# Waits carried by the operation itself in the feed-forward stages of an eight-core encoder kernel

## What was changed

`Line` gets a second method, `on`, that puts a wait on an instruction already made instead of into the stream ahead of it. In `gu` and `dn` the wait for the bank moves from ahead of the block product to its first matmul; the waits for weights and operands stay instructions of their own and now come ahead of it. On ScalarE (`snap`, `silu`) and VectorE (`addb`, `mul`, `mul4`, `acc`) the last wait moves onto the operation. In `snap` the order of two waits is thereby exchanged. The work, its order on each engine and all buffers stay.

```
+    def on(self, op, event, key):
+        v = event.value[key] if self.counted else event.value.get(key, 0)
+        if v > self.seen.get(id(event), 0):
+            self.seen[id(event)] = v
+            op._wait_ge(event.sem, v)
+        return op
...
-        def gu(st, g, p, b, first):
+        def gu(st, g, p, b, first, free=None):
...
             for kk in range(4):
                 op = mm(ps[:, b, :], lhsT=w[kk], rhs=B.hTs[:, hp, kk, :], start=first and kk == 0, stop=kk == 3,
                         skip_group_check=not first)
+                if kk == 0 and free is not None:
+                    pe.on(op, *free)
             op.then_inc(*E.gu.up((l, st, p, g)))
 
-        def dn(st, p, i, b, first):
+        def dn(st, p, i, b, first, free):
...
+                if j == 0:
+                    pe.on(op, *free)
             op.then_inc(*E.dn.up((l, st, p, i)))
...
                     if g >= 2:
-                        if GL[g - 2][0] == 0:
-                            pe.wait_ge(E.silu, (l, st, g - 2, "x4"))
-                        else:
-                            pe.wait_ge(E.mul, (l, st, g - 2, "x4"))
+                        free = (E.silu if GL[g - 2][0] == 0 else E.mul), (l, st, g - 2, "x4")
...
-                    gu(st, g, "P1", A, True)
+                    gu(st, g, "P1", A, True, free)
                 if m >= 0:
                     Am, Cm = m % 2, 4 + m % 2
-                    pe.wait_ge(E.snap, (l, st, m, "x2"))
-                    gu(st, m, "P7", Am, False)
+                    gu(st, m, "P7", Am, False, (E.snap, (l, st, m, "x2")))
...
         def snap(st, g, what, after):
-            act.wait_ge(E.gu, (l, st, after, g))
             free(st, g, what)
-            activation(out=X[:, XSLOT[g, what], :], in_=ps[:, g % 2, :], func=AF.Copy
-                       ).then_inc(*E.snap.up((l, st, g, what)))
+            op = activation(out=X[:, XSLOT[g, what], :], in_=ps[:, g % 2, :], func=AF.Copy
+                            ).then_inc(*E.snap.up((l, st, g, what)))
+            act.on(op, E.gu, (l, st, after, g))
...
             dve.wait_ge(E.snap, (l, st, g, what))
-            dve.wait_ge(E.gu, (l, st, after, g))
-            tensor_tensor(out=x, in0=x, in1=ps[:, b, :], op=ALU.add).then_inc(*E.addb.up((l, st, g, what)))
+            op = tensor_tensor(out=x, in0=x, in1=ps[:, b, :], op=ALU.add).then_inc(*E.addb.up((l, st, g, what)))
+            dve.on(op, E.gu, (l, st, after, g))
...
             dve.wait_ge(E.silu, (l, st, GATE_OF[g], "x4"))
-            dve.wait_ge(E.gu, (l, st, "P4", g))
-            tensor_tensor(out=G[:, GP[1], jp, :], in0=X[:, XSLOT[GATE_OF[g], "x4"], :], in1=ps[:, g % 2, :],
-                          op=ALU.mult).then_inc(*E.mul.up((l, st, g, "x4")))
+            op = tensor_tensor(out=G[:, GP[1], jp, :], in0=X[:, XSLOT[GATE_OF[g], "x4"], :], in1=ps[:, g % 2, :],
+                               op=ALU.mult).then_inc(*E.mul.up((l, st, g, "x4")))
+            dve.on(op, E.gu, (l, st, "P4", g))
```

More of the change, by code:

```diff
@@ L1324, in ffn @@
                     if g >= 2:
-                        if GL[g - 2][0] == 0:
-                            pe.wait_ge(E.silu, (l, st, g - 2, "x4"))
-                        else:
-                            pe.wait_ge(E.mul, (l, st, g - 2, "x4"))
+                        free = (E.silu if GL[g - 2][0] == 0 else E.mul), (l, st, g - 2, "x4")
                     elif st == 0:
-                        pe.wait_ge(E.opj, (l, 31))
+                        free = E.opj, (l, 31)
                     else:
-                        pe.wait_ge(E.acc, (l, st - 1, "P4", g))
@@ L1333, in ffn @@
-                    gu(st, g, "P1", A, True)
+                        free = E.acc, (l, st - 1, "P4", g)
+                    gu(st, g, "P1", A, True, free)
                 if m >= 0:
                     Am, Cm = m % 2, 4 + m % 2
-                    pe.wait_ge(E.snap, (l, st, m, "x2"))
-                    gu(st, m, "P7", Am, False)
+                    gu(st, m, "P7", Am, False, (E.snap, (l, st, m, "x2")))
                 if g < NJ:
                     if g >= 2:
-                        pe.wait_ge(E.addb, (l, st, g - 2, "x1"))
-                    elif st > 0:
-                        pe.wait_ge(E.acc, (l, st - 1, "P4", 2 + g))
@@ L1343, in ffn @@
-                    gu(st, g, "P2", Bb, True)
-                    pe.wait_ge(E.snap, (l, st, g, "x1"))
-                    gu(st, g, "P6", A, False)
+                        free = E.addb, (l, st, g - 2, "x1")
+                    else:
+                        free = (E.acc, (l, st - 1, "P4", 2 + g)) if st > 0 else None
+                    gu(st, g, "P2", Bb, True, free)
+                    gu(st, g, "P6", A, False, (E.snap, (l, st, g, "x1")))
                 if m >= 0:
-                    pe.wait_ge(E.snap, (l, st, m, "x3"))
@@ L1348, in ffn @@
-                    gu(st, m, "P4", Am, False)
+                    gu(st, m, "P4", Am, False, (E.snap, (l, st, m, "x3")))
                 if g < NJ:
                     if g >= 2:
[L1351 to L1354, removed]
+                        free = E.addb, (l, st, g - 2, "x2")
+                    else:
+                        free = (E.acc, (l, st - 1, "P3", 2 + g)) if st > 0 else None
@@ L1355, in ffn @@
+                    gu(st, g, "P5", C, True, free)
                 if m >= 0:
-                    pe.wait_ge(E.addb, (l, st, m, "x3"))
-                    gu(st, m, "P3", Cm, False)
+                    gu(st, m, "P3", Cm, False, (E.addb, (l, st, m, "x3")))
             n = 0
@@ L1370, in ffn @@
             for i in range(4):
[L1371 to L1377, removed]
+                free = ((E.silu, (l, st, 20, "x4")), (E.mul, (l, st, 21, "x4")), (E.addb, (l, st, 20, "x1")),
+                        (E.addb, (l, st, 21, "x1")))[i]
+                dn(st, "P1", i, i, True, free)
                 between()
             for i in range(4):
[L1380 to L1384, removed]
+                dn(st, "P2", i, 4 + i % 2, True,
+                   (E.addb, (l, st, 20 + i, "x2")) if i < 2 else (E.acc, (l, st, "P2", i - 2)))
                 between()
             for i in range(4):
-                pe.wait_ge(E.acc, (l, st, "P1", i))
-                dn(st, "P6", i, i, False)
+                dn(st, "P6", i, i, False, (E.acc, (l, st, "P1", i)))
                 between()
             for i in range(4):
-                pe.wait_ge(E.acc, (l, st, "P6", i))
-                dn(st, "P7", i, i, False)
+                dn(st, "P7", i, i, False, (E.acc, (l, st, "P6", i)))
                 between()
@@ L1395, in ffn @@
                 for i in (i0, i0 + 1):
[L1396 to L1400, removed]
+                    dn(st, "P5", i, 4 + i % 2, True,
+                       (E.acc, (l, st, "P2", i + 2)) if i < 2 else (E.acc, (l, st, "P3", i - 2)))
                     between()
                 for i in (i0, i0 + 1):
-                    pe.wait_ge(E.acc, (l, st, "P5", i))
-                    dn(st, "P3", i, 4 + i % 2, False)
+                    dn(st, "P3", i, 4 + i % 2, False, (E.acc, (l, st, "P5", i)))
                     between()
             for i in range(4):
-                pe.wait_ge(E.acc, (l, st, "P7", i))
-                dn(st, "P4", i, i, False)
+                dn(st, "P4", i, i, False, (E.acc, (l, st, "P7", i)))
                 between()
@@ L1742, in snap @@
         def snap(st, g, what, after):
-            act.wait_ge(E.gu, (l, st, after, g))
             free(st, g, what)
-            activation(out=X[:, XSLOT[g, what], :], in_=ps[:, g % 2, :], func=AF.Copy
-                       ).then_inc(*E.snap.up((l, st, g, what)))
+            op = activation(out=X[:, XSLOT[g, what], :], in_=ps[:, g % 2, :], func=AF.Copy
+                            ).then_inc(*E.snap.up((l, st, g, what)))
+            act.on(op, E.gu, (l, st, after, g))
         def silu(st, g, what):
             x = X[:, XSLOT[g, what], :]
-            act.wait_ge(E.addb, (l, st, g, what))
-            activation(out=x, in_=x, func=AF.Silu).then_inc(*E.silu.up((l, st, g, what)))
+            op = activation(out=x, in_=x, func=AF.Silu).then_inc(*E.silu.up((l, st, g, what)))
+            act.on(op, E.addb, (l, st, g, what))
         def silu4(st, g):
@@ L2195, in mul @@
             dve.wait_ge(E.silu, (l, st, GATE_OF[g], what))
-            dve.wait_ge(E.addb, (l, st, g, what))
-            tensor_tensor(out=G[:, GP[pos], jp, :], in0=X[:, XSLOT[g, what], :], in1=X[:, XSLOT[GATE_OF[g], what], :],
+            op = tensor_tensor(out=G[:, GP[pos], jp, :], in0=X[:, XSLOT[g, what], :], in1=X[:, XSLOT[GATE_OF[g], what], :],
                           op=ALU.mult).then_inc(*E.mul.up((l, st, g, what)))
+            dve.on(op, E.addb, (l, st, g, what))
         def mul4(st, g):
@@ L2219, in acc @@
                 dve.wait_ge(E.acc, (l, st, SAME_ROWS[p], i))
-            dve.wait_ge(E.dn, (l, st, p, i))
-            tensor_tensor(out=X[:, v, :], in0=X[:, v, :], in1=ps[:, b, :], op=ALU.add
```

(4 more changed lines are left out.)

## The computation

```
def swiglu(h, w_gate, w_up, w_down):
    return (jax.nn.silu(h @ w_gate) * (h @ w_up)) @ w_down

def reference(x, ...):                      # x: (8, 4096, 1024) float32, D_FF = 2816
    for l in range(2):
        h = rmsnorm(x, mix_norm_g[l])
        if l % 2 == 0:
            x = x + even_mixer(h, ...)      # convolution and pooling mixers
        else:
            x = x + odd_mixer(h, ...)       # Fourier and spatial-gating mixers
        h = rmsnorm(x, ffn_norm_g[l])
        x = x + swiglu(h, ffn_w_gate[l], ffn_w_up[l], ffn_w_down[l])
    return rmsnorm(x, final_norm_g)
```

## Where the time went without the edit

| | |
|---|---|
| median of 3 runs | 2717.86 us (2717.36 to 2721.17) |
| profiled execution | 2712.65 us, span of its slowest core (core 1) 2710.9 us |
| spans of the 8 cores | 2665.1 to 2710.9 us |
| mean granted TensorE clock of core 1 | 0.961 of full speed |
| busy: PE / PEld / DVE / ACT / POOL | 2419.4 / 1135.1 / 1692.1 / 1002.0 / 583.7 us |
| chain that ended last | PE 63%, DVE 13%, DMA 9%, issue 7%, POOL 4% |

### One profiled run, no edit

The page is one execution under the profiler, slowest core; times in us unless marked ns, Lnnn a source line. Parts: engine busy times, 40 slices in busy tenths (PEclk is TensorE's granted clock), DMA queues, the critical chain, the costliest instruction groups (busy, mean ns, idle before and its releaser), DMA issues.

```text
span 2710.9 us, 39624 instructions; the slowest of 8 cores (2665.1 to 2710.9 us)
## 1 busy us (share of the span) xinstructions
PE 2419.4 (89%) x12232; PEld 1135.1 (42%) x12232; DVE 1692.1 (62%) x2765; ACT 1002.0 (37%) x1836; POOL 583.7 (22%) x826
## 2 busy tenths in 40 slices
PE   4995768788989999999999989979899999999998
PEld 2442533333434444444444437433344444444443
DVE  2488763577557656647637887357756755666664
ACT  3551740334134224324426535024324423533431
POOL 3344000422022032012027980023200001001001
PEclk9997889899999999999999999989999999999999
DMA  7995399996777687587598643888665565456344
GB/s 177 203 185 97 85 240 309 230 219 165 251 208 238 220 236 243 188 260 224 191 267 193 166 126 110 285 273 154 155 249 198 189 219 200 162 212 234 137 168 187
DMA packets 236075, 545.74 MB, mean 201 GB/s; under 512 B 26464, under 2 KB 154720, under 8 KB 228320
## 3 DMA queue, kind: packets, MB, share of 16 engines
q1 hardware_dynamic: 164624, 495.46, 55.6%
q0 software_dynamic: 71248, 47.76, 13.4%
HBM read 450.65 MB, written 140.25 MB: 218 GB/s over the span
## 4 chain that ended last, share of the span: by engine, by line
PE 63%; DVE 13%; DMA 9%; issue 7%; POOL 4%; SPq 1%; ACT 1%; DVEq 0%; POOLq 0%; ACTq 0%
PE ps L1299 28%; PE ps L1313 18%; PE ps L1260 6%; DVE sb_X L2169 4%; PE ps L1135 3%; DMA xres<-sb_X 2%; PE ps L1155 2%; PE ps L1121 2%; DVE sb_G L2213 1%; DVE sb_G L2204 1%; DMA sb_w_in<-ev_w_in 1%; POOL sb_vrs L1066 1%; DMA sb_prep<-ffn_w_down 1%; DMA sb_slot<-wds 1%; POOL sb_vt L1073 1%
## 5 line engine op out<-in xcount | busy, mean ns | idle before, releaser
L1299 PE MATMUL ps<-sb_hTs,sb_slot 128*128 128x512 bf16 x4592 | 1037.3, 385 | 85.0 <-DVE sb_X L2169 35.6
L1299 PEld LDWEIGHTS ps<-sb_hTs,sb_slot 128*128 128x128 bf16 x4592 | 443.4, 99 | 673.0 <-issue 194.4
L2169 DVE TENSOR_TENSOR sb_X<-sb_X,ps 128x512 f32<-128x512 f32 x528 | 354.6, 684 | 335.6 <-PE ps L1299 321.4
L1313 PE MATMUL ps<-sb_slot,sb_G 128*128 128x512 bf16 x2464 | 547.3, 381 | 13.6 <-DVE sb_X L2221 9.0
L1745 ACT ACTIVATE sb_X<-ps 128x512 f32<-128x512 f32 x528 | 315.0, 597 | 602.5 <-PE ps L1299 593.4
L1313 PEld LDWEIGHTS ps<-sb_slot,sb_G 128*128 128x128 bf16 x2464 | 239.3, 98 | 296.3 <-issue 21.5
L2221 DVE TENSOR_TENSOR sb_X<-sb_X,ps 128x512 f32<-128x512 f32 x224 | 153.4, 687 | 248.0 <-PE ps L1313 248.0
L848 POOL TENSOR_SCALAR sb_rs<-sb_ss 128x1 f32<-128x1 f32 x128 | 45.3, 354 | 1177.1 <-ACT sb_hb L1582 999.1
L2197 DVE TENSOR_TENSOR sb_G<-sb_X 128x512 bf16<-128x512 f32 x264 | 188.9, 715 | 29.4 <-DVE sb_X L2169 2.5
L2213 DVE TENSOR_TENSOR sb_G<-sb_G 128x512 bf16<-128x512 bf16 x352 | 158.6, 451 | 36.6
L1921 DVE SCALAR_TENSOR_TENSOR sb_hb<-sb_xin,sb_rs,sb_gain 128x1024 bf16<-128x1024 f32 x112 | 149.4, 1334 | 49.4 <-POOL sb_rs L851 49.4
(11 more groups left out here) (144 smaller groups left out, 2690.0 us busy)
## 6 DMA issues: line engine op xcount, KB each, us to landing
sb_slot<-gud SPq DMA_DIRECT2D x130, 896.0 KB, 7.8
sb_slot<-wds SPq DMA_DIRECT2D x56, 1408.0 KB, 8.2
sb_xin<-xres SPq DMA_DIRECT2D x80, 512.0 KB, 5.7
xres<-sb_xo SPq DMA_DIRECT2D x64, 512.0 KB, 9.5
sb_X<-xres SPq DMA_DIRECT2D x64, 512.0 KB, 9.7
sb_xin<-x SPq DMA_DIRECT2D x32, 512.0 KB, 6.7
sb_xo<-x SPq DMA_DIRECT2D x32, 512.0 KB, 8.7
xres<-sb_X SPq DMA_DIRECT2D x32, 512.0 KB, 12.7
```

Of the source, the lines that this page charges most:

```text
L1299: op = mm(ps[:, b, :], lhsT=w[kk], rhs=B.hTs[:, hp, kk, :], start=first and kk == 0, stop=kk == 3, skip_group_check=not first)
L1313: op = mm(ps[:, b, :], lhsT=B.G[:, GP[wp], j, i * 128:(i + 1) * 128], rhs=B.slot[AT[n]][:, j * 512:(j + 1) * 512], start=first and j == 0, ...
L2169: tensor_tensor(out=x, in0=x, in1=ps[:, b, :], op=ALU.add).then_inc(*E.addb.up((l, st, g, what)))
```

## On the chip

Run time went down by 1.1%.

The kernel took 2688.47 us (median; 2684.68 to 2691.77) against 2717.61 us for the kernel before (2712.71 to 2721.17): ratio 0.9894, 95% interval 0.9873 to 0.9915, 29 us less. The profiled execution's slowest core (core 3) has a span of 2685.6 us, with its granted TensorE clock at 0.964 of full speed, where the slowest core before (core 1) had 0.961. Some executions of a kernel on all eight cores run at a clearly lower granted clock on one die or both and take some per cent longer; no time or clock in this text includes them.

The account below looks back on a forecast made before the run. TensorE was taken to set the pace in the feed-forward stages. Savings of 11 to 18 us on TensorE and 5 us on VectorE and ScalarE, less waits returning elsewhere, gave about 17 us less: 2701 us, range 2682 to 2720.

Parts of the forecast that it names:

- The time and its direction: Whole kernel: about 17 us less, 2701 us; chance of faster by over 0.2% put at 0.70.
- the products themselves stay: Feed-forward stages on TensorE: products busy 1037.3 and 547.3 us stay; only about 100 us idle, plus hidden stall parts, touchable.
- The weight load goes ahead of the release: TensorE's stalls: with the wait on the first product, the 0.10 us weight load can run before the bank's release.
- TensorE's term, 11 to 18 us: Stalls before TensorE's block products: 100 to 120 real ones, each 0.1 to 0.15 us shorter, 11 to 18 us saved.
- step to the number of stalls: TensorE's weight loads: 194.4 us idle put to issue, at about 0.5 to 1 us each, means 200 to 300 stalls.
- VectorE and ScalarE, 5 us: Chain freeing the bank: hundredths of a microsecond saved two or three times, 0.05 us per stall, 5 us more saved.
- Part of it comes back as waits elsewhere: Across engines: part of the saving returns as other waits, since VectorE's chain keeps its own lengths; no separate size given.
- The way to a slower kernel, 14 us more: TensorE: carried wait holds back weight load or separates products, 0.01 us in each of some 1,400 block products; 2732 us.

## Looking back

### Why the prediction was right in its outcome and wrong in its mechanism

**The main cause.** The change made the way from a release to the start of the waiting operation shorter, on both sides of the loop in which TensorE fills a bank and VectorE and ScalarE free it. A wait that is an instruction of its own costs only when it stands behind the release. TensorE's weight load started 0.115 us after the release with one wait instruction between, 0.221 us with two, and 0.053 us with the wait carried. An addition and the multiplication that needs it, both on VectorE, start 0.72 us apart in place of 0.79. With TensorE's waits alone changed the kernel took 13 us less (ratio 0.9952, 0.9932 to 0.9973), with VectorE's and ScalarE's alone 13 us less (0.9952, 0.9937 to 0.9967), and with both 29 us less (0.9894, 0.9873 to 0.9915). In the profiles the time that weight loads lose at stalls fell by 25 us per core (last column of the table below), so the stalls account for most of the 29 us.

**That it is the place and not the number of wait instructions.** An extra, long fulfilled wait per block product, some 1,450 in all, left the changed kernel at 0.9904 (0.9869 to 0.9939) of the kernel before when it stood ahead of the carried wait. In the kernel before it cost 14 us (1.0052, 1.0034 to 1.0071) behind the wait for the bank.

**A part may have come through the clock; how much is open.** In the three kernels with TensorE's waits carried the mean granted clock was 0.9658 to 0.9660, in the other five, the kernel before among them, 0.9632 to 0.9642. Estimated from the time missing to full speed (91.4 us per core after, 97.5 to 98.9 us before), that is at most 6 to 8 of the 29 us. No run holds the clock fixed, so it is not shown whether shorter stalls raised it or something else did. The prediction has no term for it.

**The time and its direction: right.** 17 us less were forecast, 2701 us; 29 us less came, 2688 us, inside the range. The argument that the products themselves stay, and that only stalls can be touched, held in the main: busy time of the gate and up products 1037.3 and 1036.1 us.

**The weight load goes ahead of the release: wrong.** The prediction let the 0.10 us load run before the bank is free. In the trace after, the wait is on the weight load of the first product: the load starts 0.05 us after VectorE's end, and the idle time of loads is put down to VectorE in place of "issue". This is the step of the mechanism that failed. What was saved is the time of the wait instructions, 0.06 us at about 120 stalls per core and 0.17 us at about 61, and nothing of the load's own 0.10 us. The Trainium skill, "Perfetto Trace Analysis", section on per-engine timelines, draws it so: an engine's instruction is pushed with its wait into a queue ahead of the engine, while a sequencer-only instruction waits in the sequencer, which is ready for the next one only after it. That agrees with the 0.053 us against 0.115 and 0.221 us here. The same section says that TensorE can pull weight loads ahead of products in flight; here a load that carries a wait began only after the release.

**TensorE's term, 11 to 18 us: about right, by luck.** The prediction took 100 to 120 stalls at 0.10 to 0.15 us each. The trace has about 181 per core at 0.10 us on average, so one number too low and one mostly too high made up for each other. (Its own step to the number of stalls was off as well: 194.4 us at 0.5 to 1 us each are 194 to 389 waits and not 200 to 300; the trace has 355 on that core.) Counted from the trace the term is 120 x 0.062 + 61 x 0.168 = 17.7 us; 13 us (7 to 18) were measured with these waits alone changed.

Part of what TensorE's shorter way saves does not seem to count. The stalls that end with VectorE's multiplication out of the bank number 73 to 80 per core. Before, about 48 of them had two wait instructions behind the release and about 31 had one, so by the same count carrying TensorE's waits should save 10 us there; the table has 3.5 us. It gives the lost time of weight loads, beyond their step of 0.216 us, by kernel, mean of eight cores in one profile each; the last column moves by 2 to 3 us with where a stall is taken to begin:

| | at these stalls, us | at all stalls of the stages, us |
|---|---|---|
| before | 45.7 | 168.9 |
| TensorE's waits alone | 42.2 | 158.5 |
| VectorE's and ScalarE's alone | 38.1 | 151.1 |
| the multiplication's own wait alone | 40.2 | 157.7 |
| the whole change | 34.4 | 144.0 |

At the stalls of the first column TensorE's part saves least. A reason that fits: the release comes when VectorE has worked through its own row of operations, additions, multiplications and sums, which run back to back over such tiles; a load that starts sooner then waits for the next release longer, while each gap taken out of VectorE's row moves the release itself. This was not tested by itself.

**VectorE and ScalarE, 5 us: too small.** This is the term that was mis-sized; it measured 13 us (9 to 17). The prediction took a few hundredths of a microsecond in two or three places per stall, and thought of waits for other engines. It overlooked that VectorE also waits for itself: the multiplication's wait for the addition just before it cost time at every one of 264 places. The idle time ahead of them went from 29.4 to 9.1 us, and with that wait alone carried the kernel took 8 us less (0.9971, 0.9958 to 0.9985). The remaining 5 us, the shorter way from TensorE's end to copies, additions and accumulations, follow by subtraction only, and with these intervals they can be nothing.

**Part of it comes back as waits elsewhere: right within a half, not seen between the halves.** Of the 20.3 us of gaps taken out ahead of VectorE's multiplications (29.4 less 9.1) 8 us reached the kernel's time, and of TensorE's 17.7 us at the point estimate 13. The two halves multiply to 0.9904 against 0.9894 for the whole, so neither half took from the other anything that these intervals could show.

**The way to a slower kernel, 14 us more: its first half is there, without the cost.** The prediction feared that a carried wait holds the weight load back too, or keeps products apart. It does hold the load back. But where the wait is fulfilled in time, the load and its product keep their step of 0.216 us from the one before.

**Open:** how much is the order of TensorE's two waits. With the wait for the bank put last, but still an instruction of its own, the kernel took 4 us less with an interval of 0.9969 to 1.0004; the trace shows nearly all stalls with two instructions gone, and the lost time at all stalls within 1 us of that before. The share is small if there is one; the time alone does not settle it.

### What to carry to other kernels

Look at the instructions between a release and the operation that waits for it: every wait instruction there costs, the same one ahead of the wait that really ends last costs next to nothing. So put the wait that ends last at the end, carried by the operation, and do this on each engine of the loop; an engine's wait for its own operation just before belongs to it too, since here it cost time at all 264 places. Count the stalls in the trace, not the waits in the program, and do not add up every gap: of 20 us of gaps on VectorE 8 us counted.

### What the runs showed of the hardware

- A wait put on a product of TensorE is held by its weight load, so the load is not done ahead of it: about 169 stalls per core with the load 0.053 us behind the release.
- Release to weight load on TensorE: 0.053 us with the wait carried, 0.115, 0.221 and 0.327 us with one, two and three wait instructions in the way, about 0.106 us for each further one, though these were long fulfilled (three: the kernel before with the extra wait behind that for the bank). The Trainium skill, "Advanced Engine Details and Errata", section "Network/Comms", gives 50 to 100 ns for reading a semaphore from a sequencer; the step in the trace is a little above its upper end, and no run shows whether it is such a read.
- On VectorE a wait instruction for its own operation just before costs about 0.07 us (0.79 us from addition to multiplication with it, 0.72 us without); one that is fulfilled while the operation before still runs does not show (0.61 us from a multiplication to the next operation, before and after).
